# Retrieval rows of layer 0's last head split by tokens, attention queries among them, and another order and depth of the weight stream

### Which function is being tuned?

```python
def gmlp_mixer(h, w_in, b_in, ln_g, ln_b, w_s, b_s, w_out, b_out):
    z = jax.nn.gelu(h @ w_in + b_in, approximate=False)
    u, v = jnp.split(z, 2, axis=-1)
    v = layernorm(v, ln_g, ln_b)
    ...
    sv = jnp.einsum('gij,bnjgc->bnigc', w, v) + b_s.T[:, :, None]
    return (u * sv.reshape(B, S, SG_HALF)) @ w_out + b_out

def swa_mixer(h, rel_bias, w_qkv, b_qkv, sinks, w_o, b_o):
    qkv = h @ w_qkv + b_qkv
    ...
    # a query chunk of 64 tokens sees its own and the chunk before
    logits = jnp.einsum('bcqhgd,bcshd->bchgqs', q, kb) + bias
    probs = jax.nn.softmax(jnp.concatenate([logits, sink], axis=-1), axis=-1)[..., :BAND]
    out = jnp.einsum('bchgqs,bcshd->bcqhgd', probs, vb)
    return out @ w_o + b_o

def peer_ffn(h, w_query, b_query, sub_keys, u_table, v_table):
    q = (hf @ w_query + b_query).reshape(T, PEER_HEADS, 2, PEER_DK_HALF)
    scores = jnp.einsum('thpd,hpnd->thpn', q, sub_keys)
    ...
    # 8 heads, the best 16 experts of 16384 for each head and token
    act = jax.nn.gelu(jnp.einsum('td,tkd->tk', xb, u_sel), approximate=False) * gb
    return jnp.einsum('tk,tkd->td', act, v_sel)

def reference(...):
    # layer 0: gmlp_mixer, layer 1: swa_mixer; peer_ffn behind each
    for layer in range(2):
        x = x + mixer(rmsnorm(x, norm_mix_g[layer]), ...)
        x = x + peer_ffn(rmsnorm(x, norm_ffn_g[layer]), ...)
    return rmsnorm(x, norm_out_g)
```

### Which lines change?

The weight stream: the ring has 20 places instead of 18, and the first four chunks of the retrieval queries go to 16 KB per partition of their own, at the start of the space that the slots use later. Four chunks instead of ten come as single loads, and pairs start with the fifth chunk; the ring places that the pairs fill are cleared by ScalarE, VectorE and GpSimd. The index of the pairs is loaded as integers instead of being converted. Pairs up to the last attention query chunk (96 chunks) are issued ahead of layer 0's gathers, 90 before. The place of slot n moves by two.

The last head of layer 0: its 16 slots are split. In the first eight, the partitions of the own 64 tokens hold experts 0 to 7 of those tokens and the other 64 partitions hold experts 8 to 15 of the same tokens; the last eight do the same for the other 64 tokens. For this the indices and gates are swapped between the halves through TensorE, and the rows of h are copied to both halves. The own tokens are added, transposed and scaled one slot after their part ends, and six of the eight attention query steps stand one behind each of the next six slots. The other tokens' addition, transposes and the last two query steps follow the last slot.

```diff
-RAW = 18
-FIRST = 10
-
-PAIRS_AFTER = 6
-PRESETS_AT = 8
-CLEAR_LATER = 14
+RAW = 20
+FIRST = 4
+
+EARLY_AT = AT_Q[0]
+EARLY = 2 * PER_HEAD
+EARLY_BEHIND = AT_OUT + 10
+
+PRESETS_AFTER = 4
+ACT_CLEARS = range(4, 6)
+DVE_CLEARS = range(6, 9)
+POOL_CLEARS = range(9, 15)
 PAIRS_IN = (CHUNKS - FIRST) // 2
-PAIRS_EARLY = (HELD_BACK - FIRST) // 2
+PAIRS_EARLY = (SPLITS + RAW + EARLY - FIRST) // 2
+PAIRS_FREE = (AT_KV + RAW - FIRST) // 2
...
+BATCH = TOPK // 2
+BATCH_UNIT = UNITS[0] - 1
+BATCH_COL = BATCH_UNIT * TOPK
+OWN_SLOT = SLOTS[0] - TOPK
+REST_SLOT = SLOTS[0] - BATCH
+SWAP_MM_AFTER, SWAP_INDEX_AFTER = 7, 8
+SWAP_GATE_MM_AFTER, SWAP_GATE_AFTER = 10, 12
+OWN_ROWS_AFTER, REST_ROWS_AT = EXTRA_AT[0] + 2, OWN_SLOT
+OWN_ADD_AT = REST_SLOT
+AQ_TURN_AT = 5
+OWN_AQ = (1, 1, 1, 1, 1, 1)
...
+        def place(n):
+
+            return n if n < EARLY_AT else n - EARLY
+
+        def is_early(n):
+
+            return EARLY_AT <= n < EARLY_AT + EARLY
+
+        def chunk(n):
+
+            return first_q[:, n - EARLY_AT, :] if is_early(n) else raw[:, place(n) % RAW, :]
...
-            for n in range(FIRST):
-                if n == EXT_AT:
-                    sp.dma_start(x_ext[:], a["x_ext"]).then_inc(x_in[1], DONE)
-                if n == AHEAD:
-                    sp.dma_start(pair_at[:], a["pair_at"]).then_inc(pair_at_in, DONE)
-                    sp.dma_start(bias_rows[:], a["bias_rows"]).then_inc(bias_rows_in, DONE)
-                    sp.dma_start(token_sum[:], a["token_sum"]).then_inc(token_sum_in, DONE)
-                if n == PRESETS_AT:
-                    load_preset(PRESET)
-                sp.dma_start(raw[:, n, :], a["stream"][n]).then_inc(raw_in[n], DONE)
-
-            for g in range(PRESET + 1, V_GROUPS):
+            sp.dma_start(raw[:, 0, :], a["stream"][:, 0:D]).then_inc(raw_in[0], DONE)
+            sp.dma_start(pair_row[:], a["pair_at"]).then_inc(pair_row_in, DONE)
+            sp.dma_start(raw[:, 1, :], a["stream"][:, D:2 * D]).then_inc(raw_in[1], DONE)
+            sp.dma_start(raw[:, 2:4, :].rearrange("p a d -> p (a d)"), a["stream"][:, 2 * D:4 * D]).then_inc(raw_in[2], DONE)
+            sp.dma_start(bias_rows[:], a["bias_rows"]).then_inc(bias_rows_in, DONE)
+            sp.dma_start(x_ext[:], a["x_ext"]).then_inc(x_in[1], DONE)
+
+            sp.wait_ge(hi_done, PRESETS_AFTER)
+            for g in range(PRESET, V_GROUPS):
...
+                if is_early(n):
+
+                    pool.wait_ge(sv_done, SG_GROUPS)
+                    at = n - EARLY_AT
+                    pool.indirect_dma_start(first_q[:, at:at + 2, :].rearrange("p a d -> p (a d)"), None, a["pairs"],
+                                            bass.IndirectOffsetOnAxis(pair_row[:, k:k + 1], 0),
+                                            bounds_check=PAIRS_IN * P - 1, oob_is_err=False).then_inc(
+                        early_in[at // 2], DONE)
+                    return
+                to = place(n) % RAW
+                held = place(n) + 1 - RAW
+                if held >= EARLY_AT:
+                    held += EARLY
...
+                elif n in ACT_CLEARS:
+
+                    pool.wait_ge(act_cleared, len(ACT_CLEARS))
+                elif n in DVE_CLEARS:
+
+                    pool.wait_ge(dve_cleared, n + 2 - DVE_CLEARS[0] if n + 1 in DVE_CLEARS else len(DVE_CLEARS))
+                    if n + 1 in POOL_CLEARS:
+                        pool.wait_ge(pool_cleared, 1)
+                else:
+
+                    if n > POOL_CLEARS[0] and n + 1 not in POOL_CLEARS:
+                        for m in range(n, n + 2):
+                            if m not in POOL_CLEARS:
+                                clear(m)
+                    pool.wait_ge(pool_cleared, n + 2 - POOL_CLEARS[0])
...
+                elif layer == 0 and uv_at(n) < UV_FROM:
+
+                    pool.wait_ge(pe_done, EARLY_AT + EARLY)
...
             for k in range(PAIRS_EARLY):
-                pair(k)
-
-            pair(PAIRS_EARLY)
+                if k not in early:
+                    pair(k)
+                if k == 2:
+                    pool.memset(tail[:], 0.0).then_inc(tail_set, 1)
+                if FIRST + 2 * k == EARLY_BEHIND + RAW + EARLY - 2:
+                    for early_k in early:
+                        pair(early_k)
 
             for s in range(SLOTS[0] - SPLIT):
                 gather(0, s)
             gather_halves(0)
 
-            for k in range(PAIRS_EARLY + 1, PAIRS_IN):
+            for k in range(PAIRS_EARLY, PAIRS_IN):
...
+            def swap_map():
+
+                dve.wait_ge(token_sum_in, DONE)
+                seq.add(nc.vector.tensor_tensor(shed_to[:], token_sum[:], ident[:], ALU.subtract))
+
+            def swap_blocks(to, at_col):
+
+                own, rest = slice(0, OWN), slice(OWN, P)
+                seq.add(nc.vector.tensor_copy(to[rest, BATCH_COL:BATCH_COL + BATCH],
+                                              ps[rest, SHED_BANK[0], at_col + BATCH:at_col + TOPK]))
+                return nc.vector.tensor_copy(to[own, BATCH_COL + BATCH:BATCH_COL + TOPK],
+                                             ps[own, SHED_BANK[0], at_col:at_col + BATCH])
+
+            def swap_index():
+                dve.wait_ge(moved_mm, 3)
+                seq.link(swap_blocks(expert, 0))
+                last_rows(0)
+
+            def swap_gates_in():
+                nc.vector.tensor_copy(swap_in[:, TOPK:2 * TOPK], gate[:, BATCH_COL:BATCH_COL + TOPK]).then_inc(
+                    swap_in_done, 1)
+
+            def swap_gates():
+                dve.wait_ge(swap_in_done, 2)
+                dve.wait_ge(moved_mm, 4)
+                swap_blocks(gate, TOPK).then_inc(swapped, 1)
+                dve.wait_ge(swapped, 1)
+
+            def add_own():
+
+                dve.wait_ge(slot_done, REST_SLOT)
+                for half in range(HALVES):
+                    cut = half_cut(half)
+                    nc.vector.tensor_tensor(x[0:OWN, cut], x[0:OWN, cut], ps[0:OWN, ACC + half, :], ALU.add).then_inc(
+                        x_added, 1)
+
+            def evict_some_hT(blocks, n_tr, bank, tokens):
+
+                dve.wait_ge(tr_done, n_tr)
+                n = blocks.stop - blocks.start
+                nc.vector.tensor_tensor(
+                    hT[:, blocks, tokens], ps[:, bank, 0:n * OWN].rearrange("p (c t) -> p c t", t=OWN),
+                    gain_cols[:, N_MIX1 - N_FFN0 + 1, blocks].unsqueeze(2).broadcast_to([P, n, OWN]),
+                    ALU.mult).then_inc(hT_done, 1)
...
+                    b = batch_of(layer, s)
+                    cols, spread = (P, ident[:]) if layer == 0 and b is None else (OWN, token_sum[:, 0:OWN])
...
+                    if b is not None:
+                        dve.wait_ge(rows_mm, b + 1)
+                        rows_of = ps[:, H_BATCH[b]:H_BATCH[b] + HALVES, :].rearrange("p a c -> p (a c)")
...
+                        if layer == 0 and u + 1 == BATCH_UNIT:
+                            if i == SWAP_INDEX_AFTER:
+                                swap_index()
+                            if i == SWAP_GATE_AFTER:
+                                swap_gates()
...
+                    if layer == 0 and s == OWN_ADD_AT:
+                        add_own()
+                    if layer == 0 and s == OWN_ADD_AT + 1:
+                        evict_some_hT(slice(0, DC), 7, 4, slice(0, OWN))
+                    if layer == 0 and s == OWN_ADD_AT + 2:
+                        dve.wait_ge(att_rows_in, ATT_ROWS * DONE)
+                        seq.add(nc.vector.tensor_scalar(aq_bias[:], aq_bias[:], HEAD_DIM ** -0.5, None, ALU.mult))
+                        seq.add(nc.vector.tensor_tensor(x_rest[0:OWN, :], x_rest[0:OWN, :], x[0:OWN, half_cut(0)], ALU.add))
...
-            add_and_turn(2, slot_done, SLOTS[0], N_MIX1, 6)
+            for half in range(HALVES):
+                if half == 0:
+                    dve.wait_ge(half_done, 2)
+                else:
+                    dve.wait_ge(slot_done, SLOTS[0])
+                cut = half_cut(half)
+                nc.vector.tensor_tensor(x[OWN:P, cut], x[OWN:P, cut], ps[OWN:P, ACC + half, :], ALU.add).then_inc(x_added, 1)
+            for half in range(HALVES):
+                evict_some_hT(slice(half * HALF_BLOCKS, (half + 1) * HALF_BLOCKS), 8 + half, half, slice(OWN, P))
...
+            def swap(k):
+
+                pe.wait_ge(swap_in_done, k + 1)
+                cut = slice(k * TOPK, (k + 1) * TOPK)
+                nc.tensor.matmul(ps[:, SHED_BANK[0], cut], shed_to[:], swap_in[:, cut], start=True, stop=True,
+                                 skip_group_check=True).then_inc(moved_mm, 1)
+
+            def batch_rows(b):
+
+                pe.wait_ge(token_sum_in, DONE)
+                rows = slice(b * OWN, (b + 1) * OWN)
+                for half in range(HALVES):
+                    mm = nc.tensor.matmul(ps[:, H_BATCH[b] + half, :], token_sum[rows, :], h[rows, half_cut(half)],
```

(109 more changed lines are left out.)

97 lines of the change are left out of this document (57 added, 40 removed).

### What does the profiler show before the change?

One profiled execution on the slowest core, in us unless ns is written; L12 is line 12 of the kernel. 1 busy time (PEld: TensorE's weight loads), 2 busy tenths in 40 slices (PEclk: granted clock), 3 DMA queues, 4 the chain that ended last, 5 costly groups with the idle time before them and its releaser, 6 DMA issues.

```text
span 705.5 us, 7173 instructions; the slowest of 8 cores (651.7 to 705.5 us)
## 1 busy us (share of the span) xinstructions
PE 584.6 (83%) x2112; PEld 284.5 (40%) x2112; DVE 530.3 (75%) x1261; ACT 206.0 (29%) x450; POOL 324.5 (46%) x273
## 2 busy tenths in 40 slices
PE   7999999995999999787786877978994776657777
PEld 4677777774555544232222322322652231101111
DVE  5487799978968798786968878765425869887665
ACT  5586788642121313020020202102331121202002
POOL 4333443225444465364654445854315346655440
PEclk9999999998899999999999999999997798777669
DMA  8999999999999999999999999999999999999996
GB/s 250 289 374 396 422 409 353 382 334 331 425 418 422 420 423 420 421 421 421 422 422 421 421 420 421 420 422 416 421 419 367 397 354 407 422 421 422 421 422 244
DMA packets 44325, 279.26 MB, mean 396 GB/s; under 512 B 6080, under 2 KB 6592, under 8 KB 12928
## 3 DMA queue, kind: packets, MB, share of 16 engines
q0 software_dynamic: 36944, 261.37, 90.8%
q1 hardware_dynamic: 7344, 17.45, 7.6%
HBM read 279.59 MB, written 0.26 MB: 397 GB/s over the span
## 4 chain that ended last, share of the span: by engine, by line
DMA 31%; PE 27%; DVE 25%; issue 9%; ACT 3%; SPq 2%; POOL 1%; another core or an unknown queue 1%; POOLq 0%; DVEq 0%; ACTq 0%
DMA uv<-experts,expert 21%; PE ps L1583 11%; DVE gain L1073 7%; DMA ws_rows<-ws_rows 4%; DMA uv<-experts,expert_uv 4%; DVE w_lo L852 4%; PE ps L1461 2%; PE ps L1504 2%; PE ps L1589 2%; DVE diag L1100 2%; DMA raw<-stream 2%; PE ps L1412 1%; PE ps L1868 1%; PE ps L1353 1%
## 5 line engine op out<-in xcount | busy, mean ns | idle before, releaser
L550 POOL DMA_INDIRECT uv<-experts,expert x187 | 232.4, 1243 | 230.5 <-PE ps L1583 127.2
L1583 PE MATMUL ps<-uv,diag 128*128 128x512 f32 x516 | 247.6, 614 | 50.6 <-DVE diag L1100 47.8
L1073 DVE CUSTOM_DVE_ANT_0 gain<-uv,h_sb 128x1024 f32<-128x1024 f32 x192 | 234.7, 1222 | 41.7 <-DMA uv<-experts,expert 41.0
L1583 PEld LDWEIGHTS ps<-uv,diag 128*128 128x128 f32 x516 | 91.5, 191 | 188.5 <-DVE diag L1100 114.6
L652 ACT ACTIVATE act_v<-dot 128x1 f32<-128x1 f32 x193 | 39.0, 202 | 350.0 <-DVE dot L1073 344.4
L1589 PE MATMUL ps<-uv,diag 128*64 128x512 f32 x256 | 91.8, 809 | 50.8 <-DVE diag L1100 48.7
L524 POOL DMA_INDIRECT raw<-pairs,pair_row x57 | 70.7, 1240 | 113.7 <-DVE w_lo L852 47.5
L852 DVE TENSOR_TENSOR w_lo<-raw,w_hi 128x1024 fp32r<-128x1024 f32 x72 | 84.8, 1219 | 21.2 <-ACT w_hi L600 21.0
L600 ACT ACTIVATE w_hi<-raw 128x1024 fp32r<-128x1024 f32 x72 | 75.1, 1057 | 28.7 <-PE ps L1355 15.2
L1100 DVE TENSOR_SCALAR diag<-ident,act_v,gate 128x128 f32<-128x128 f32 x128 | 45.4, 355 | 34.6 <-ACT act_v L652 33.5
L1589 PEld LDWEIGHTS ps<-uv,diag 128*64 128x64 f32 x256 | 15.2, 162 | 120.5 <-DVE diag L1100 112.8
(11 more groups left out here) (264 smaller groups left out, 585.2 us busy)
## 6 DMA issues: line engine op xcount, KB each, us to landing
raw<-stream SPq DMA_DIRECT2D x10, 512.0 KB, 10.8
gb<-ln_gb SPq DMA_DIRECT2D x8, 384.0 KB
uv<-experts,expert POOLq DMA_INDIRECT x187
keys<-keys SPq DMA_DIRECT2D x2, 1024.0 KB, 9.2
bias_bc<-bias_rows SPq DMA_DIRECT2D x4, 256.0 KB, 20.7
raw<-pairs,pair_row POOLq DMA_INDIRECT x57, 12.5
ws_rows<-ws_rows SPq DMA_DIRECT2D x1, 768.0 KB
x_sb<-x_win SPq DMA_DIRECT2D x1, 512.0 KB, 4.2
```

Of the source, the lines that this page charges most:

```text
L550: pool.indirect_dma_start(uv[:, n % UV, :], None, a[f"experts{layer}"], bass.IndirectOffsetOnAxis(expert[:, col:col + 1], 0), bounds_check ...
L1073: nc.vector.tensor_tensor_reduce(gain[:], uv[:, r, 0:D], rows_of, 1.0, 0.0, ALU.mult, ALU.add, dot[:, s:s + 1]).then_inc(dot_done, 1)
L1583: mm = nc.tensor.matmul(ps[:, ACC + half, :], diag[:, at_diag, :], uv[:, r, D + half * HALF:D + (half + 1) * HALF], start=s == 0, stop=last)
```

### How fast was the old version?

| what | value |
|---|---|
| median of 3 runs | 706.83 us (705.35 to 709.82) |
| profiled execution, span of the slowest core | 705.5 us |
| spans of cores 0, 2, 4, 6 | 705.5, 701.1, 700.7, 701.9 us |
| spans of cores 1, 3, 5, 7 | 651.7 to 654.5 us |
| TensorE, VectorE, GpSimd, ScalarE busy | 83%, 75%, 46%, 29% |
| moved by DMA | 279.26 MB, mean 396 GB/s |
| of it by the queue of GpSimd's gathers | 261.37 MB, 90.8% of the 16 engines' span |
| of it by SyncE's queue | 17.45 MB, 7.6% |

### What was expected?

It took DMA to bound both retrieval stages and attention, with a TensorE chain between setting layer 1's first gathers; -5.5 +1 -1.5 +0.5 -1 gave -6.5 us, so 700 us, range 693 to 706.

### Did it help?

Slower: a run takes 0.55% more time than it did.

The changed kernel takes 711.35 us (median) against 706.83 us before, both over 17 runs; the ratio is 1.0055 with a 95% interval of 1.0038 to 1.0071. It is 0.55% slower; the ratio is taken over the fast runs, while the medians include slow ones, one before and three after, in which the cores of one die show a lower granted clock. The profiled execution took 709.55 us with a span of 707.8 us on its slowest core, which is now core 4.

A forecast was written before the change was run, and what follows sets the result against it.

The forecast's parts named there:

- Six of eight attention query steps go among the last eight slots, 5.5 us saved, 1 us of it lost to the slots' lag: Turn into attention: six of eight 0.91 us steps leave the TensorE chain, -5.5 us; six slots lag, about +1 us.
- The six weight chunks fetched earlier (3.1 MB) fit into the slack ahead of the gathers: At 150 to 170 us, slack with room for 2.5 MB takes the chunks; queues free 5 to 7 us as well.
- Fewer single loads and earlier pairs give 1.5 us at the start: Between 10 and 30 us TensorE idles 3.7 us; 1.5 us of it comes back and carries through.
- A shorter queue at layer 1's start gives 1 us: At the second layer's start, a shorter DMA queue saves 1 us.
- 0.5 us for swap, row products and clears: The swap, extra row products and clears land on engines with slack and cost 0.5 us.
- The way to the other side, 711 us, with the first pairs later than the single chunks were and the slots held back: Last head's swap and query steps hold back slots, first pairs land later; gather chain ends some 8 us later: 711 us.

### Why was the prediction wrong?

The prediction was 700 us with a range of 693 to 706; it is 711.35 us against 706.83 before. The main cause of the slowdown is the start: a 256 KB load that ScalarE needs early, x_ext, was put last among SyncE's first loads and then shared the DMA engines with pairs of weight chunks, 1 MB each, that GpSimd issued behind it. It was read at 15.6 to 20.8 us, core by core, instead of 13.8 to 14.5, on the slowest core ScalarE stood 4.75 us before it with a landed chunk behind, and layer 0's first gather of the slowest core came at 169.0 us instead of 163.6. With that load alone moved two places up, the kernel took 707.09 us, 0.9996 of the time before: its 4.2 us are as much as the whole slowdown (0.55%, 3.9 us).

Step by step:

- *Six of eight attention query steps go among the last eight slots, 5.5 us saved, 1 us of it lost to the slots' lag.* The sum was right, its terms were not, and the match is in part luck. From slot 121 (of 129 in layer 0) to the first matmul of the attention's keys it took 24.6 us instead of 29.2 on one core, 4.6 us less, where 4.5 were forecast. But with the steps put back behind the last slot that stretch took 27.6 us, so the steps are worth 3.0 us: 5.1 saved, 2.1 lost to the lag. That kernel was 3.2 us slower than the change. The other 1.6 us came with the rest of the change, which this term left out; no run takes that apart.
- *The six weight chunks fetched earlier (3.1 MB) fit into the slack ahead of the gathers.* Wrong, they cost what the query steps saved. From the first slot's dot product to slot 121's it took 3.3 to 5.0 us more on the four working cores (302.0 instead of 298.7 on one), against 4.4 to 4.8 us saved behind slot 121. The prediction's own room, 2.5 MB, was 0.6 MB short, and it put that at nothing. And a part of the room was lost: GpSimd issues in order, and the four early query chunks, which wait for the last gating product, stood ahead of pairs whose places were free. It waited 9.34 us, and DMA fell to 258 GB/s at 140 to 150 us (374 before on the same core). With the early chunks issued four pairs later the slots took 1.5 to 2.5 us less and the kernel 709.33 us (ratio 1.0022). With the six chunks behind the gathers, and the same 9.3 us wait, the slots took 2.1 to 4.5 us less, so the wait costs only together with these chunks, whose bytes come when the gathers want the queue. Leaving them behind the gathers is no way out: 719.26 us, as TensorE then waits 8.1 us for them.
- *Fewer single loads and earlier pairs give 1.5 us at the start.* This is the step that turned the sign. More bytes did come on the slowest core (369 instead of 308 GB/s at 10 to 20 us), but the prediction counted bytes and not which load the first waiting engine needs. Measured at layer 0's first gather of the slowest core, the term was +5.4 us (169.0 against 163.6) instead of -1.5. That the pairs are what delays x_ext was shown by making them wait until x_ext had landed: it was then read at 15.7 to 16.8 us on every core, although its place was unchanged. But that kernel took 715.44 us, since ScalarE then waited 8.9 us for chunk 4; the cure is the order of the single loads, not later pairs.
- *A shorter queue at layer 1's start gives 1 us.* Little of it is seen. From the keys to layer 1's first gather it takes 30.4 us on two of four cores before (31.2 and 31.9 on the others) and on all of them after, from there to the end 171.0 to 174.6 us before and 172.3 to 172.9 after. The queue does run dry there (258 GB/s at 530 to 540 us), but then the chain of scores and top experts decides, not the queue: on core 4 GpSimd waits 8.68 us for the expert numbers before that gather.
- *0.5 us for swap, row products and clears.* Not measured alone.
- *The way to the other side, 711 us, with the first pairs later than the single chunks were and the slots held back.* The time was met, which is luck, as the way was another: the pairs were too early for another load, not too late, and what held the slots up to 121 back were mostly the six weight chunks: without them ahead of the gathers, and with the swap kept, they took 298.6 to 299.8 us.

With x_ext moved up and the early chunks later, the kernel took 705.26 us (ratio 0.9969): the two edits together bring 6.1 us. So the forecast -6.5 us was too large even without these losses; -2.2 us is what is left, with an interval that all but touches zero (0.9940 to 0.9999). The remaining 4 us are seen in two places, though no run takes them apart: the first gathers came at 163.0 to 164.2 us, against 162.3 to 163.6 before, so the 1.5 us at the start did not come at all, and the slots up to 121 still took 1.6 to 4.0 us more (300.3 to 302.1 against 297.9 to 298.7), which fits the six chunks ahead of the gathers.

The Trainium skill, "DMA: Bandwidth & Descriptors", section "Queues, rings and completion order", says that each DMA engine takes turns between the queue rows that have work, a packet at a time. The traces fit this, though they show when a load lands and not the turns: x_ext, issued at 4.50 us on SyncE's queue, landed 16.25 us later where the queue of the pairs began at 8.99 us, and 10.5 us after its issue where that began at 11.51 us.

### What carries over to other kernels?

When loads are reordered or moved to another queue, look up for each engine the first instruction that waits for a load, and place the loads in that order; the rate of bytes at the start doesn't show it (here it rose from 308 to 369 GB/s while TensorE worked less). Where one engine issues loads in order, put a load that waits for a late event as far back as its reader allows, or it holds back all loads behind it (here for 9.34 us). Work that goes among DMA-bound slots must have its operands there beforehand; a step that waits for its own load there costs more than it saves (here 8.1 us of waiting, and 719.26 us for the kernel).

### What did the runs show of the hardware?

- A small load's landing hangs on when another queue begins. Over the sixteen working cores of the four kernels that share the changed start, one execution each, those four whose first pair was issued at 11.15 to 11.88 us read x_ext at 15.2 to 16.0 us, and those twelve with 8.0 to 9.9 us read it at 18.5 to 21.5 us. There was nothing between. With the first pair held until x_ext had landed, it was read at 15.7 to 16.8 us on all four cores.
- That moment was itself set by a load, the 30 KB index of the pairs, for which GpSimd waited 1.8 to 5.7 us. The working cores of one execution differed by up to 7.8 us in their first gather (162.5 to 170.3 us), and the slowest one is the kernel's time.
- TensorE held its pace with two kinds of work woven together: in the last slots 0.43 us steps of slots and queries alternate at a granted clock of 1.00 (490 to 510 us on core 4 of the changed kernel), a slot with a query step taking 2.57 us from start to start (487.66, 490.23, 492.81 and 495.38 us in the chain of waits).
